# TensorE waits for the ones at the sum of squares, and runs twelve products of zeros first

## The chip, the cores and the metric

One core of one Trainium2 chip runs the whole program. The metric is device time in microseconds for one execution. A run of a kernel is one execution, and the medians below are over three of them.

## The reference, cut to what matters

One layer of a decoder trunk is computed for 256 prompt tokens and 8 sample tokens together, 264 in all, in float32: a half-step feed-forward network, a mixer (RWKV-7 time mixing beside dilated window attention), and a second half-step network. The part that the change touches is the start of the first network:

```python
def rms_norm(x, g):
    xf = f32(x)
    y = xf * lax.rsqrt(jnp.mean(xf * xf, axis=-1, keepdims=True) + NORM_EPS)
    return (y * f32(g)).astype(x.dtype)

def swiglu_half_ffn(x, norm_g, w_in, w_out):
    h = rms_norm(x, norm_g)
    gate, up = jnp.split(h @ w_in, 2, axis=-1)
    return 0.5 * ((jax.nn.silu(gate) * up) @ w_out)
```

D_MODEL is 2048 and D_FF 5632.

## The kernel before, in words

Activations lie with features on the partitions: x is 16 tiles of 128 features by 264 tokens. Weights come in half blocks `raw` of 128x1024, 8 tiles of 128x128, through a ring of four slots. Each float32 matrix product is made of three faster ones: a value is split into a rounded high part and the rest, and the products high by high, high by low and low by high are summed (lines 267, 268 and 269 of `products`). So a half block is 8 x 3 = 24 products of 264 columns, and a block is two half blocks.

The splitting is the other engines' work. For weights ScalarE makes `whi` (`split_hi`, line 234) and VectorE makes `wlo` (`split_lo`, line 240); for activations ScalarE makes `hhi` (line 297) and VectorE `hlo` (line 303). The root mean square isn't applied to x before the product. Its reciprocal `rstd` is multiplied into the results as they leave their banks (`leave`, line 426 and on), so the products of the first blocks start before the sum of squares is known.

The order at the start is written out by hand for each engine:

- SyncE issues the gains, then the four quarters of x with the first two half blocks of weights between them, then `ones` (line 1579), then the other weights (line 1590). A half block is loaded when VectorE has made `wlo` from the one that was in its slot.
- ScalarE makes `hhi` of tiles 0 to 3, `whi` of half block 0, `hhi` of tiles 4 to 11, `whi` of half block 1, `hhi` of tiles 12 to 15, `whi` of half block 2, the squares of two quarters of x, `whi` of half blocks 3 and 4, and the squares of the other two. From half block 4 on a `whi` also waits for TensorE to be done with the slot.
- VectorE follows with `hlo` and `wlo` in the same order. After `wlo` of half block 4 it adds up the squares (`x_squares_dve`, lines 318, 320 and 322) into `acc`, which is the first half of the tile `pst`, and only then goes on with `wlo` of half block 5.
- TensorE waits for `ones` first of all, then takes the half blocks in order. A half block waits for its `wlo`, and each tile of the first block for its `hlo`. After three blocks (half blocks 0 to 5) `sums_pe` multiplies `ones` by `acc` into bank 7 (line 344), a product of plain float32. ScalarE takes the root of it (line 348), VectorE the reciprocal (line 352), and the first results can leave their banks.

Bank 7 and `pst` have no other use before that sum. Results of blocks take banks 0 to 3 in turn.

Of the kernel before, what the change touches and what calls it, by code (L numbers as in the profile page):

```python
# [26 lines left out]
P = 128  # L27
SEQ, DEC = 256, 8
T = SEQ + DEC
# [34 lines left out]
BODY = 4  # L64
HALF = 8 * P
AUX = 4


PHASES = []
# [102 lines left out]
def build(nc, ins, outs, side, xs):  # L172
    with ExitStack() as ctx:
# [5 lines left out]
        def sb(name, shape, dt=F32):  # L179

            at = at_free[0]
            at_free[0] = at + -(-4 * int(np.prod(shape[1:])) // 32) * 32
            return put(name, at, shape[1:], dt)

        def sem(name):
            return ctx.enter_context(nc.semaphore(name))
# [11 lines left out]
        banks = [ctx.enter_context(nc.psum_tensor(f"bank{i}", [P, 512], F32)) for i in range(8)]  # L198
# [5 lines left out]
        pst = sb("pst", [P, 2, T])  # L204
# [7 lines left out]
        gains_in, ones_in = sem("gains_in"), sem("ones_in")  # L212
# [5 lines left out]
        evac = sem("evac")  # L218
        silu_done = sem("silu_done")
        mid_done = sem("mid_done")  # L220
        xsq_done, xsum_done = sem("xsq_done"), sem("xsum_done")
        sq_done, ssum_done, ss_done, root_done, hhi_done, h_done = map(
            sem, ("sq_done", "ssum_done", "ss_done", "root_done", "hhi_done", "h_done"))
        stored = sem("stored")
# [1 line left out]
        act, dve, pe = nc.scalar, nc.vector, nc.tensor  # L226
# [9 lines left out]
        def split_lo(u, i, n):  # L236

            s = u % RING
            dve.wait_ge(hi_done, u + 1 + 2 * BODY * i)
            dve.tensor_tensor(wlo[:, s, 0:n], raw[:, s, 0:n], whi[:, s, 0:n].bitcast(F32),  # L240
                              ALU.subtract).then_inc(lo_done, 1)
# [41 lines left out]
        def x_ready(eng, r, n, i=0):  # L283

            if r == 0:
                eng.wait_ge(x_in[n // 4], 16)
            else:
                eng.wait_ge(evac, BANKS + FIRST[last_out[r - 1]] + n + 1 + BODY * i)
# [10 lines left out]
        def h_dve(r, n, i=0):  # L299

            m = n + BODY * i
            dve.wait_ge(hhi_done, DT * r + m + 1)
            dve.scalar_tensor_tensor(hlo[:, m], x[:, m], gained(r, n, i), hhi[:, m].bitcast(F32), ALU.mult,  # L303
                                     ALU.subtract).then_inc(h_done, 1)
# [33 lines left out]

        def sums_pe(r):
            if r == 0:  # L340
                pe.wait_ge(xsum_done, 1)
            else:
                pe.wait_ge(ssum_done, (DT - 1) * r)
            pe.matmul(banks[7][:, 0:T], ones[:], acc, start=True, stop=True).then_inc(ss_done, 1)
# [10 lines left out]
        def ffn_pe(f, r):  # L355
            for q, kt in enumerate(FFN_PARTS):
                first = q == 0
                pairs = (FT if f == 2 else 0) + sum(FFN_PARTS[:q])

                def hidden_there(k):  # L360
                    if k == 0 or k >= kt - 2:
                        pe.wait_ge(mid_done, pairs + max(k + 1, kt - 2))

                def up_down(n, i):
                    products(f"ffn{f}_in{q}", n, i, [(result(f"ffn{f}_in{q}", n), DT, hhi, hlo)],
                             h_there(r) if n == 0 and first else None)
                    if n == 2 and first:
                        sums_pe(r)
                walk(pe, f"ffn{f}_in{q}", up_down, BODY if first else 0)
                walk(pe, f"ffn{f}_out{q}", lambda n, i: products(  # L370
                    f"ffn{f}_out{q}", n, i, [(result(f"ffn{f}_out{q}", n), kt, mhi, mlo)],
                    hidden_there if n == 0 else None))
# [163 lines left out]

        A4 = banks[AUX:AUX + 4]

# [712 lines left out]
        def mix_pe():  # L1251
            for n in range(3):
                products("lora", n, 0, [(result("lora", n), DT, hhi, hlo)], h_there(1) if n == 0 else None)
                if n == 0:
                    sums_pe(1)
# [315 lines left out]
        @block.sync  # L1571
        def _(sp):
            sp.dma_start(xin_gains[:], ins["gains"]).then_inc(gains_in, 16)
            for q in range(4):
                sp.dma_start(x[:, 4 * q:4 * q + 4], ins["x"][:, 4 * q:4 * q + 4]).then_inc(x_in[q], 16)
                if q < 2:
                    sp.dma_start(raw[:, q], w[q * P * HALF:(q + 1) * P * HALF].rearrange("(p n) -> p n", p=P)
                                 ).then_inc(landed[q], 16)
            sp.dma_start(ones[:], ins["ones"]).then_inc(ones_in, 16)
            for name, n, kt in PHASES:  # L1580
                b0 = FIRST[name]
                at = OFFSET[b0] * P * P
                cols = kt // 2 * P
                src = w[at:at + n * P * kt * P].rearrange("(u p n) -> u p n", p=P, n=cols)

                def load(k, i):
                    u = 2 * b0 + k
                    if u >= RING or not isinstance(i, int):
                        sp.wait_ge(lo_done, u - RING + 1 + RING * i)
                    sp.dma_start(raw[:, u % RING, 0:cols], src[k + RING * i]).then_inc(landed[u % RING], 16)  # L1590
                first = RING if b0 == 0 else 0
                for k in range(2, first):
                    load(k, 0)
                loops = (2 * n - first) // RING
                if loops:
                    with sp.Fori(0, loops) as i:
                        for k in range(RING):
                            load(first + k, i)
                for k in range(first + RING * loops, 2 * n):
                    load(k, 0)  # L1600
            for m in range(DT):
                sp.wait_ge(evac, BANKS + NBLK - DT + m + 1)
                sp.dma_start(outs["y"][:, m], x[:, m]).then_inc(stored, 16)
            sp.wait_ge(stored, 16 * DT)
# [16 lines left out]

        @block.vector
        def _(_dve):
            dve.memset(eps[:, 0:1], EPS)
            dve.memset(eps[:, 1:2], LN_EPS).then_inc(evac, BANKS)
            dve.wait_ge(gains_in, 16)
            for u, tiles in enumerate((range(4), range(4, 12), range(12, DT))):
                for n in tiles:
                    x_ready(dve, 0, n)
                    h_dve(0, n)  # L1630
                split_lo(u, 0, HALF)
            ffn_dve(1, 0)
            mix_dve()
            ffn_dve(2, 2)

        @block.tensor
        def _(_pe):
            pe.sem_inc(half_done, 1)
            pe.wait_ge(ones_in, 16)
            ffn_pe(1, 0)  # L1640
            mix_pe()
            ffn_pe(2, 2)
# [99 lines left out]
```

## Time and profile before

| what | us |
|---|---|
| timed runs, median of 3 | 2375.39 |
| timed runs, lowest and highest | 2370.84 and 2375.87 |
| the profiled execution, its own time | 2369.65 |
| the profiled execution, its span from first to last instruction | 2367.8 |

The trace is of the profiled execution, so durations and instants are those of the 2369.65 us run; it lies 5.74 us below the median of the timed ones. An instant is counted from the start of the span.

### The profile page before, as it was taken

Reading aid. Unit: us, or ns where it says so; the run is one execution under the profiler, and the core shown is the slowest. Engines: PE = TensorE matmul, PEld = TensorE weight load, DVE = VectorE, ACT = ScalarE, POOL = GpSimd, SP = SyncE. Lnnn points to the kernel's source line nnn. Section 1 sums busy time; section 2 is a strip of 40 time slices with the busy share of each in tenths; the row PEclk is TensorE's granted clock in tenths of the full one; section 3 lists DMA queues with packets and bytes.
Section 4 is the critical chain, followed back from the end, with each engine's and each line's share of the span. In section 5 each row is a group of like instructions: output and inputs, shape, how many; then the busy total and the mean of one; then the engine's idle time right before and its main releaser. Section 6 shows DMA issues by size and latency. Waiting matters only on the chain.

```text
span 2367.8 us, 57851 instructions
## 1 busy us (share of the span) xinstructions
PE 2340.5 (99%) x23317; PEld 2311.3 (98%) x23317; DVE 1457.0 (62%) x1997; ACT 984.3 (42%) x1264; POOL 83.1 (4%) x137
## 2 busy tenths in 40 slices
PE   7999999999999999999899999999999999999999
PEld 7999999999999999999899999999999999999999
DVE  6555455555557578677667676766555555545554
ACT  5333334333334544565222336544433334333333
POOL 0000000000002100000000000120000000000000
PEclk9999999999999999999999999999999999999999
DMA  6666566555555845434333636655555555555555
GB/s 236 201 225 210 182 218 241 184 180 183 181 168 174 287 160 180 136 133 158 117 107 105 214 120 189 231 180 184 181 183 179 182 182 182 182 179 179 184 169 170
DMA packets 123043, 428.28 MB, mean 181 GB/s; under 512 B 14344, under 2 KB 20616, under 8 KB 122000
## 3 DMA queue, kind: packets, MB, share of 16 engines
q1 hardware_dynamic: 117504, 393.49, 50.2%
q0 software_dynamic: 5392, 32.63, 4.2%
q8 instruction: 117, 1.92, 0.3%
q14 instruction: 30, 0.25, 0.0%
HBM read 415.20 MB, written 21.33 MB: 184 GB/s over the span
## 4 chain that ended last, share of the span: by engine, by line
PE 94%; DVE 2%; ACT 1%; issue 1%; DVEq 1%; DMA 0%; ACTq 0%; SPq 0%
PE bank L267 30%; PE bank L268 29%; PE bank L269 29%; PE bank L1230 3%; DVE wlo L240 1%; ACT whi L234 1%; DMA x<-in_x 0%; PE bank L1414 0%; PE bank L1549 0%; DVE cum L1081 0%; PE bank L1364 0%; PE bank L1272 0%; PE bank L1340 0%; ACT rkv L666 0%; PE bank L1565 0%
## 5 line engine op out<-in xcount | busy, mean ns | idle before, releaser
L240 DVE TENSOR_TENSOR wlo<-raw,whi 128x1024 fp32r<-128x1024 f32 (+3 forms) x794 | 913.9, 1155 | 616.4 <-ACT whi L234 613.9
L267 PE MATMUL bank<-hhi,whi 128*128 128x264 f32 x4048 | 1166.5, 288 | 13.2 <-DVE hlo L303 12.5
L234 ACT ACTIVATE whi<-raw 128x1024 fp32r<-128x1024 f32 (+3 forms) x794 | 792.8, 1001 | 895.8 <-PE bank L269 874.3
L268 PE MATMUL bank<-hlo,whi 128*128 128x264 f32 x4048 | 1150.6, 284 | 0.0
L269 PE MATMUL bank<-hhi,wlo 128*128 128x264 f32 x4048 | 1149.2, 284 | 0.0
L267 PEld LDWEIGHTS bank<-hhi,whi 128*128 128x128 f32 x4048 | 765.9, 189 | 24.4 <-DMA ones<-in_ones 12.5
L268 PEld LDWEIGHTS bank<-hlo,whi 128*128 128x128 f32 x4048 | 766.4, 189 | 0.9
L269 PEld LDWEIGHTS bank<-hhi,wlo 128*128 128x128 f32 x4048 | 762.5, 188 | 0.0
L267 PE MATMUL bank<-mhi,whi 128*128 128x264 f32 x1408 | 399.5, 284 | 0.0
L269 PE MATMUL bank<-mhi,wlo 128*128 128x264 f32 x1408 | 398.9, 283 | 0.0
L268 PE MATMUL bank<-mlo,whi 128*128 128x264 f32 x1408 | 398.9, 283 | 0.0
L268 PEld LDWEIGHTS bank<-mlo,whi 128*128 128x128 f32 x1408 | 265.3, 188 | 0.0
L267 PEld LDWEIGHTS bank<-mhi,whi 128*128 128x128 f32 x1408 | 265.2, 188 | 0.0
L269 PEld LDWEIGHTS bank<-mhi,wlo 128*128 128x128 f32 x1408 | 264.0, 188 | 0.0
L381 ACT ACTIVATE silu<-gated 128x264 f32<-128x264 f32 x88 | 37.3, 424 | 203.7 <-DVE gated L426 203.7
L442 DVE SCALAR_TENSOR_TENSOR x<-bank,x 128x264 f32 (+1 forms) x96 | 41.5, 433 | 58.9 <-PE bank L269 58.9
L267 PE MATMUL bank<-mghi,whi 128*128 128x264 f32 x256 | 72.6, 284 | 0.0
L268 PE MATMUL bank<-mglo,whi 128*128 128x264 f32 x256 | 72.5, 283 | 0.0
L269 PE MATMUL bank<-mghi,wlo 128*128 128x264 f32 x256 | 72.5, 283 | 0.0
L426 DVE TENSOR_TENSOR gated<-bank,rstd 128x264 f32<-128x264 f32 x88 | 38.1, 433 | 48.0 <-PE bank L269 47.9
L297 ACT ACTIVATE hhi<-x,gains 128x264 fp32r<-128x264 f32 (+1 forms) x48 | 23.4, 512 | 75.8 <-DVE x L1035 39.2
L303 DVE SCALAR_TENSOR_TENSOR hlo<-x,gains,hhi 128x264 fp32r<-128x264 f32 (+1 forms) x48 | 32.3, 695 | 32.4 <-ACT hhi L297 32.3
(266 smaller groups left out, 1660.9 us busy)
## 6 DMA issues: line engine op xcount, KB each, us to landing
raw<-in_weights SPq DMA_DIRECT2D x666, 512.0 KB, 3.3
raw<-in_weights SPq DMA_DIRECT2D x64, 384.0 KB, 3.0
out_skv<-in_cache POOLq DMA_DIRECT2D x16, 512.0 KB, 3.8
raw<-in_weights SPq DMA_DIRECT2D x32, 256.0 KB, 3.0
raw<-in_weights SPq DMA_DIRECT2D x32, 192.0 KB, 2.5
side<-stg POOLq DMA_DIRECT2D x18, 132.0 KB, 3.6
gates<-side POOLq DMA_DIRECT2D x1, 2376.0 KB, 14.9
x<-in_x SPq DMA_DIRECT2D x4, 528.0 KB, 7.0
```

The source lines that it names most:

```text
L234: act.activation(whi[:, u % RING, 0:n], raw[:, u % RING, 0:n], ACT.Copy).then_inc(hi_done, 1)
L240: dve.tensor_tensor(wlo[:, s, 0:n], raw[:, s, 0:n], whi[:, s, 0:n].bitcast(F32), ALU.subtract).then_inc(lo_done, 1)
L267: pe.matmul(bank[:, 0:T], hi, xhi[:, k], start=(k == 0), stop=False)
L268: pe.matmul(bank[:, 0:T], hi, xlo[:, k], start=False, stop=False)
L269: mm = pe.matmul(bank[:, 0:T], lo, xhi[:, k], start=False, stop=(k == kt - 1))
L297: act.activation(hhi[:, m], x[:, m], ACT.Copy, scale=gained(r, n, i)).then_inc(hhi_done, 1)
L303: dve.scalar_tensor_tensor(hlo[:, m], x[:, m], gained(r, n, i), hhi[:, m].bitcast(F32), ALU.mult, ALU.subtract).then_inc(h_done, 1)
L381: act.activation(silu[:, n // 2 % 2], gated[:, n // 2 % 2], ACT.Silu).then_inc(silu_done, 1)
L426: dve.tensor_tensor(gated[:, slot], result(name, n)[:, 0:T], rstd[:], ALU.mult).then_inc(evac, 1)
L442: dve.scalar_tensor_tensor(x[:, m], result(out, n)[:, 0:T], 0.5, x[:, m], ALU.mult, ALU.add).then_inc(evac, 1)
L1230: return pe.matmul(A4[bank][half(p ^ to), C * j:C * j + C], lhs(j, p ^ frm), rhs(j, p ^ frm), start=first is None or (first and j == 0), s ...
```

## The change

Three things. TensorE's wait for `ones` goes from the head of its program to the first `sums_pe`, in front of the wait for the added squares. VectorE begins with a memset of `acc`, 128x264 zeros in float32, and counts it in a new semaphore `zero_done`. TensorE waits for that and runs twelve products of these zeros, 128x128 by 128x264 in plain float32, into bank 7, ahead of all its other work.

```diff
+WARM = 12
...
         def sums_pe(r):
             if r == 0:
+                pe.wait_ge(ones_in, 16)
                 pe.wait_ge(xsum_done, 1)
...
         def _(_dve):
+            dve.memset(pst[:, 0], 0.0).then_inc(zero_done, 1)
             dve.memset(eps[:, 0:1], EPS)
             dve.memset(eps[:, 1:2], LN_EPS).then_inc(evac, BANKS)
             dve.wait_ge(gains_in, 16)
...
         def _(_pe):
             pe.sem_inc(half_done, 1)
-            pe.wait_ge(ones_in, 16)
+            pe.wait_ge(zero_done, 1)
+            for _ in range(WARM):
+                pe.matmul(banks[7][:, 0:T], pst[:, 0, 0:P], pst[:, 0], start=True, stop=True)
             ffn_pe(1, 0)
```

## Rows read from the trace of the kernel before

**Rows 1.** The page's first part: busy time of the engines and share of the span.
```profile
PE 2340.5 (99%) x23317; PEld 2311.3 (98%) x23317; DVE 1457.0 (62%) x1997; ACT 984.3 (42%) x1264; POOL 83.1 (4%) x137
```
**Rows 2.** Busy time by stage: stage, length, engines, PEclk (granted), DMA share, GB/s.
```profile
12.50:18.15 5.65, 5.65 (x25) 5.65 (x26) 4.76 (x8) 5.65 (x10) 0.00 (x0) 1.00 0.68 262
18.15:32.56 14.41, 14.41 (x120) 14.41 (x120) 11.82 (x11) 9.27 (x9) 0.00 (x0) 1.00 0.54 177
```
**Rows 3.** The same of PE alone, single microseconds of the mixer: PE, PEclk, DMA.
```profile
945.00:946.00 1.00, 0.11 (x13) 1.00 0.01 4
...
1127.00:1128.00 1.00, 0.00 (x0) 0.75 0.92 332
...
1132.00:1133.00 1.00, 1.00 (x7) 0.50 0.00 0
...
1134.00:1135.00 1.00, 1.00 (x8) 0.84 0.00 0
```
**Rows 4.** The chain of waits, first 60 us: start, length, what.
```profile
3.10 7.83 DMA x<-in_x
...
12.50 0.59 PE bank L267
...
32.73 0.45 PE bank L344 x2
```
**Rows 5.** The tile `ones`: its transfer, who waited for it, time to landing.
```profile
L1579 SPq DMA_DIRECT2D ones<-in_ones x1: 633/633/633, 4.5 to 4.5; - x1
...
  PEld bank L267: 12.5, 1
...
DMA to landing us min/median/max: 7.9/7.9/7.9
```
**Rows 6.** VectorE in order of time: start, length, instructions, idle before them.
```profile
8.62 1.23 DVE L240 TENSOR_TENSOR wlo<-raw,whi 128x1024 fp32r<-128x1024 f32 x1 [0.34 <-ACT whi L234]
9.76 3.52 DVE L303 SCALAR_TENSOR_TENSOR hlo<-x,gains,hhi 128x264 fp32r<-128x264 f32 x8
13.66 1.23 DVE L240 TENSOR_TENSOR wlo<-raw,whi 128x1024 fp32r<-128x1024 f32 x1 [0.38 <-ACT whi L234]
...
16.42 1.22 DVE L240 TENSOR_TENSOR wlo<-raw,whi 128x1024 fp32r<-128x1024 f32 x1
19.13 2.36 DVE L240 TENSOR_TENSOR wlo<-raw,whi 128x1024 fp32r<-128x1024 f32 x2 [1.49 <-ACT whi L234]
21.41 3.92 DVE L318 TENSOR_TENSOR sq<-sq 128x1056 f32<-128x1056 f32 x3
...
26.18 0.43 DVE L322 TENSOR_TENSOR pst<-sq 128x264 f32<-128x264 f32 x1
26.53 3.49 DVE L240 TENSOR_TENSOR wlo<-raw,whi 128x1024 fp32r<-128x1024 f32 x3
```
**Rows 7.** A memset in the mixer, line 925: durations in ns, shape.
```profile
L925 DVE MEMSET qd<- x1: 378/378/378, 923.5 to 923.5; 128x384 f32 x1
```
**Rows 8.** ScalarE in order of time.
```profile
5.91 1.73 ACT L297 ACTIVATE hhi<-x,gains 128x264 fp32r<-128x264 f32 x4 [3.67 <-DMA x<-in_x]
...
10.95 1.73 ACT L297 ACTIVATE hhi<-x,gains 128x264 fp32r<-128x264 f32 x4 [0.74 <-DMA x<-in_x]
...
18.05 1.99 ACT L234 ACTIVATE whi<-raw 128x1024 fp32r<-128x1024 f32 x2
```
**Rows 9.** TensorE in the mixer in order of time, the two longest gaps there.
```profile
1122.59 0.27 PE L1230 MATMUL bank<-rkv 64*64 64x64 f32 x2 [2.22 <-DVE ak L1132]
...
1130.13 0.37 PE L1230 MATMUL bank<-rkv 64*64 64x64 f32 x2 [5.56 <-issue]
```
**Rows 10.** TensorE's product records in order of time: half 5, the sum, half 9.
```profile
29.66 0.28 PE L267 MATMUL bank<-hhi,whi 128*128 128x264 f32 x1
...
32.56 0.61 PE L344 MATMUL bank<-pst,ones 128*128 128x264 f32 x2
...
41.84 0.39 PE L267 MATMUL bank<-hhi,whi 128*128 128x264 f32 x1
```

More of the change, by code:

```diff
@@ L220, in build @@
         mid_done = sem("mid_done")
-        xsq_done, xsum_done = sem("xsq_done"), sem("xsum_done")
+        xsq_done, xsum_done, zero_done = sem("xsq_done"), sem("xsum_done"), sem("zero_done")
         sq_done, ssum_done, ss_done, root_done, hhi_done, h_done = map(
```

## The prediction

> **What bounds the kernel now.** I read the page's first part first: TensorE (PE) is busy 2340.5 us of a span of 2367.8 [rows 1]. So a gain has to come out of the 27.3 us in which PE does nothing, or out of the stretches in which its products run slowly. Next the busy time by stage [rows 2]: the reader should divide. From 12.5 to 18.15 us PE does 25 products in 5.65 us, 0.22 us each; from 18.15 to 32.56 it does 120 in 14.41 us, 0.12 each. The products are the same, so PE begins at half speed and comes to full speed at about 18.1 us. The granted-clock column reads 1.00 in both stretches, but this is the pace that goes with a granted 0.50 elsewhere: 7 product records in one microsecond at 0.50 [rows 3], the 1.2 GHz level, against 2.4 GHz later.
>
> The chain of waits then says what the first 12.5 us hang on: x arriving, and the first product at 12.50 [rows 4]. The view of the tile `ones` corrects it: `ones` is issued at 4.5 us, takes 7.9 us to land, so it is there at 12.4, and PE's first weight load waited 12.5 us for it [rows 5]. Its own operands were there earlier: the first `wlo` ends at 8.62 + 1.23 = 9.85 us [rows 6]. So the wait removed is worth 12.5 - 9.9 = 2.6 us at the first product, and the slow pace is worth up to 25 x 0.10 = 2.5 us more. The question is how much of these 5.1 us is left when VectorE (DVE) and ScalarE (ACT) set the pace of what PE eats.
>
> **The change part by part.**
>
> *The memset.* A 128x384 fill takes 0.38 us [rows 7], so one of 128x264 takes less; I take 0.28. It is ahead of `eps` and of the increments that ACT waits for. ACT then waits until 5.91 us for x [rows 8], and DVE's next work starts after ACT's, so it costs nothing; without that cover 0.28 us. PE starts its twelve products at about 0.85 + 0.28 + some handing over, 1.3 us.
>
> *The twelve products.* They are plain f32, and the trace has such a product: the sum of squares is two records, 0.45 us together at full clock [rows 4]. At the low clock it is between 0.45 x 0.22 / 0.12 = 0.83 and 0.90. How long PE stays low after it starts is bounded by two rows: 5.65 us at the start [rows 2], and 4.2 us in the mixer, from the restart at 1130.13 to about 1134.3 [rows 3, 9]. With 4.2: 4.7 products low and 7.3 at 0.45 end at 8.8 us. With 5.65: 6.3 low and 5.7 at 0.45 end at 9.5. Both are before 9.9, so they cost nothing. If zeros did not raise the clock at all, twelve take 10.0 to 10.8 us and end at 11.3 to 12.1, in front of the real work. I take 9.5.
>
> *The first half block.* PE waits for nothing but its data now. A half block is 24 products, 8 tiles times 3, 2.9 us at full clock. Half 0 starts at 9.91. Tiles 0 to 3 end at 11.36. DVE writes the eight `hlo` tiles from 9.76 at 0.43 us apart [rows 6], the fourth of them at 11.5, so tiles 4 to 7 follow without a stop: end 12.8. In the kernel before that point is near 17.9.
>
> *What is late next.* The gain of 5.1 us is now handed to the supply. Half 1 needs the second `wlo`, 13.66 + 1.23 = 14.89 [rows 6], 14.95 at PE: PE idles 2.1 us, and has given that much back. It ends at 17.85. Half 2 needs 17.64, half 3 20.36, half 4 21.49: all there when PE comes, so PE goes 17.85, 20.75, 23.65, 26.55. Half 5 needs the `wlo` that DVE makes after its additions of the squares: they run from 21.41 to 26.6, and the next `wlo` is 26.53 + 1.23 = 27.76 [rows 6]. PE waits there 1.26 us, from 26.55 to 27.81. Nothing in that DVE row depends on PE: its work is unbroken from 19.13, released by ACT's `whi` at 18.05, and ACT has worked on without a pause since x arrived at 10.95 (six rows of it, of which the first and the last stand) [rows 8]. So the start of half 5 is set by x, ACT and DVE, and it is 27.81 whatever PE's clock or the wait for `ones`. In the kernel before half 5 starts at 29.66 [rows 10]. **The sum is 29.66 - 27.81 = 1.85 us.**
>
> *Whether it lasts.* The sum of squares follows at 30.7 instead of 32.56 [rows 10]; the wait for `ones` that now stands there was met 18 us before, so it and the product and the square root behind it lose nothing. The root, the reciprocal and the next `whi` and `wlo` are a chain from that sum and move with it; PE's small stop at 41.84 [rows 10] is the end of that chain and moves too. Halves 6 and 7 have their `wlo` by 30.0, when PE is in half 5. After this PE has hardly an idle moment, so 1.85 us should arrive at the end.
>
> *A rule against this.* After the 2.22 us gap at 1120.4 us no low clock follows; the 5.56 us gap before 1130.13 brings 0.50 [rows 3, 9]. My timeline has waits of about 0.4 to 1.1, 2.1 and 1.26 us, none longer than the one that did no harm, so I keep full clock. The Trainium skill, page TensorE: Matmul & The Clock Gate, section Loop structure matters more than you think, says that a wait for transfers between bursts of matmuls lets TensorE go cold; by that rule the sum would be the 0.55 to 1.25 us of the second rival. The trace agrees with it for the 5.56 us gap and not for the 2.22 us one.
>
> **The sum against the times.** The profiled execution took 2369.65 us: it would become 2367.8. The three timed runs have their median at 2375.39, 5.74 us above the profiled one, and span 5.0 us among themselves, so the forecast for a median like it is 2375.39 - 1.85 = **2373.5 us**, 0.08% less. About 0.2%, 4.75 us, is what a measurement of this kernel can tell from no change.
>
> **The rivals.**
>
> *Zeros do not raise the clock.* Then half 0 starts at 11.3 to 12.1 and runs low, and everything after is as before but 0.4 to 1.2 us earlier: 2374.2 to 2375.0. No row shows a product of zeros, and that is all that speaks for it; against it, both starts of PE that the rows show came to full pace within 5.65 us [rows 2, 3].
>
> *The clock is raised and falls again in the 2.1 us wait before half 1.* Half 1 from 14.95 at 0.22 us: if low lasts 5.65 us, it ends at 20.2, and halves 2 to 5 at 23.3, 26.2, 29.1, 32.0, against 32.56: 0.55 us left, 2374.8. If low lasts 4.2 us, 18 or 19 products are low, half 5 ends at 31.3: 1.25 us, 2374.1. For it: three gaps follow on each other. Against it: the 2.22 us gap [rows 9].
>
> *TensorE is never held by half 5.* If DVE's additions came later or went faster, PE would go on from 26.55: gain 3.1 us, 2372.3. Against it: their order on DVE is not touched, and there is no idle time ahead of them.
>
> *A clock fall more: slower.* PE in the mixer goes through stretches near the edge, as 945 to 946 us with 11% busy and still 1.00 [rows 3]. All its later work comes 1.85 us sooner, and which gap just drops the clock can change. A fall lasts about 6.8 us, from 1127.5 to 1134.3 [rows 3]; over dense products that is 6.8 x (1 - 0.12 / 0.22) = 3.1 us. Then 2373.5 + 3.1 = 2376.6, slower by 0.05%; it decides as soon as one such gap falls that did not, and two of them pass 0.2% nearly. By the same price one fall fewer gives 2370.4, a gain of 0.21%.
>
> **How the numbers follow.** The forecast with 1.85 us has 0.55. Zeros without effect 0.10; falling again at the start 0.10; never held 0.05; one fall more 0.08; one fall fewer 0.08; two falls more, or anything else in that direction, 0.04. Only the fall fewer, and the few microseconds that runs of one kernel lie apart, reach 0.2% faster: 0.11. Slower by 0.2%: two falls and the same spread, 0.05. Within: 0.84. The range takes in the cases at 2370.4 to 2376.6, which makes its upper end 2376.8; below, it is opened to 2367.0, since the profiled execution of the kernel before lies 5.7 us under the median and the same 1.85 us less would be 2367.8. The forecast's own range, for a median like the one before, is 2372.3 to 2374.2.
>
> **What would show each step.** In the profile of the changed kernel: 24 records of zeros from about 1.3 us, the first ones 0.4 us apart or more and the last ones about 0.22; the first `whi` product at about 9.9 with 0.12 us to the next; PE idle until about 14.95; PE waiting about 1.3 us for DVE's `wlo` before half 5, at about 27.8; the sum of squares at about 30.7; from there rows 1.85 us earlier than before. The prediction is wrong if DVE's additions do not start near 21.4, if PE's products are still 0.22 us apart after 9.9, or if the granted clock in the mixer has another number of low stretches than before, one of which is that of 1127 to 1134 us [rows 3].

## The result and the profile after

The changed kernel takes 2361.66 us (median of 7 runs, 2358.67 to 2372.22); the kernel before took 2370.84 us beside it (7 runs, 2368.22 to 2377.3). The ratio is 0.9963, 95% interval 0.995 to 0.9977: 0.37% or about 9 us faster, where 0.08% and 1.85 us were forecast. The time lies below the range, and the forecast of no measurable change is wrong. Part of the distance in microseconds is only that the median of before, from three runs 2375.39, is 2370.84 from seven; in the ratio, the forecast was 0.9992.

The profiled execution of the changed kernel is its longest run: 2372.22 us, when the other six lie between 2358.67 and 2361.83. Its start can be read; for the later stages a second profile of the unchanged code, 2363.91 us long, is read beside it. It is called the second profile below.

The page's first part, which answers [rows 1], and the row of instruction traffic from its list of DMA queues (packets, MB, share of 16 engines' span):
```profile
span 2370.3 us, 57900 instructions
...
PE 2352.3 (99%) x23341; PEld 2320.5 (98%) x23341; DVE 1456.6 (61%) x1998; ACT 983.6 (41%) x1264; POOL 83.1 (4%) x137
...
q8 instruction: 117, 1.92, 0.3%
```
The products and the weight loads have grown by 24 each, DVE by the memset. These 48 instructions look like nothing; the last row, which the page of before has with the same numbers, says why they are not. The instructions themselves are brought by DMA, in packets of 1.92 MB / 117, about 16 KB each.

The start, TensorE in order of time in the changed kernel (start, length, what, idle before it and what ended that), against [rows 2, 4, 10]:
```profile
1.21 8.29 PE L1644 MATMUL bank<-pst 128*128 128x264 f32 x24 [1.21 <-DVE pst L1626]
9.83 0.36 PE L268 MATMUL bank<-hhi,whi 128*128 128x264 f32 x1 [0.33 <-issue]
10.03 0.28 PE L269 MATMUL bank<-hlo,whi 128*128 128x264 f32 x1
10.15 0.29 PE L270 MATMUL bank<-hhi,wlo 128*128 128x264 f32 x1
...
14.84 0.39 PE L268 MATMUL bank<-hhi,whi 128*128 128x264 f32 x1 [1.87 <-DVE wlo L241]
...
27.71 0.39 PE L268 MATMUL bank<-hhi,whi 128*128 128x264 f32 x1 [0.99 <-DVE wlo L241]
...
30.73 0.61 PE L346 MATMUL bank<-pst,ones 128*128 128x264 f32 x2
```
The reader should take the starts one after another. The zeros fill 1.21 to 9.50 us. The first real product is at 9.83, not 12.50, the next at 10.03, and from there they follow 0.12 us apart. Half 1 waits for its `wlo` until 14.84, half 5 for its until 27.71, and the sum of squares starts at 30.73 instead of 32.56: 1.83 us gained, 1.85 in the prediction's sum.

How long the gain lasts, a row of ScalarE in the mixer begins to show, in the kernel before:
```profile
803.09 0.42 ACT L680 ACTIVATE lora<-lora 64x264 f32<-64x264 f32 x1
```
and in the changed kernel:
```profile
801.10 0.42 ACT L682 ACTIVATE lora<-lora 64x264 f32<-64x264 f32 x1
```
At 800 us it is 1.99 us. Laid beside each other product by product, the two executions keep this distance until 812 us. Then both profiles of the change lose it again. At 819 us TensorE waits for ScalarE's `wlog`, a low clock follows, and by 825 us the first profile has fallen back by 6.1 us against the profile before, from 1.99 us ahead to 4.14 behind; the second falls back by 4.2 us, from 2.45 ahead to 1.73 behind. So in these two executions the gain of the start doesn't reach the end.

Nearly all that the second profile gains by its end, it gains at a single place behind that. [Rows 9] show a stop of 5.56 us before 1130.13 us, and [rows 3] the 0.50 clock behind it. Here is the chain of waits of the kernel before at that place (start, length, what):
```profile
1122.46 0.14 issue
1122.59 1.98 PE bank L1230 x120
1124.57 5.56 issue
1130.13 0.49 PE bank L1230 x8
1130.62 0.52 PE bank L267
```
and in the second profile of the changed kernel:
```profile
1124.51 0.14 issue
1124.65 2.09 PE bank L1232 x128
1126.74 0.32 PE bank L268
```
The burst is one block of 128 product records, lines 1486 and 1487 of the kernel before, and the waits for its operands all stand ahead of it. It starts 2.06 us later in the second profile than before. Before, TensorE stopped after 120 of them, in the middle, for 5.56 us in which it waited for nothing that the profile shows ("issue"); after, it runs all 128 in one piece. A stop inside such a burst cannot be a tile. At 1136 us the second profile is 5.6 us ahead: it has gained 7.6 us here, the 5.56 us of the stop and 2.1 us behind it. What is left of such stops is short, as the waits of TensorE in the second profile show (us in total, times, longest us):
```profile
PE bank L1388 <- issue: 1.6, 1, 1.6
PE bank L1232 <- issue: 1.5, 4, 0.7
```

What TensorE stood for is seen in the DMA queues. In the kernel before, GpSimd issues its load of the states:
```profile
1119.69 0.56 POOL L632 DMA_DIRECT2D sst<-in_swkv  x1 [158.37 <-DVE obl L978]
```
It is 2 MB and takes 10.6 us to land. The queues of that kernel between 1121 and 1127.7 us (packets, MB, share of 16 engines):
```profile
q0 software_dynamic: 123, 1.83, 84.0%
q1 hardware_dynamic: 47, 0.13, 4.9%
```
and between 1127.7 and 1129:
```profile
q0 software_dynamic: 47, 0.31, 61.1%
q1 hardware_dynamic: 7, 0.03, 6.3%
q8 instruction: 1, 0.02, 4.4%
```
No instruction packet moves until the load is nearly through; one does then, and TensorE goes on at 1130.13. In the second profile of the changed kernel the load is issued at
```profile
1121.75 0.56 POOL L634 DMA_DIRECT2D sst<-in_swkv  x1 [158.38 <-DVE obl L980]
```
and between 1121 and 1122.5 us, ahead of its first packets, the queues moved
```profile
q1 hardware_dynamic: 80, 0.27, 68.7%
q8 instruction: 1, 0.02, 3.8%
```

So the theory that the experiments have to test is this. **The stream:** the change pushes everything behind it 48 instructions further along TensorE's program. At 0.12 us a product, each with its weight load, 48 instructions are 24 products or 2.9 us of work, so the piece of program that the burst needs is asked for 2.9 us earlier against the work, ahead of the load and not behind it. The 5.56 us stop goes, and with it the stretch of low clock behind it (about 2 us). **The rivals:** the zeros keep the clock up, or the earlier start itself shifts the mixer past the collision.

### The profile page after: what moved, and what is told of

Same layout as the page of the kernel before. It is cut to its first block, busy times and chain, and to the rows that moved or that the text cites. A ratio compares the mean times of both kernels' runs of the same rounds, so it can differ in the third digit from the quotient of the medians.

```text
span 2370.3 us, 57900 instructions
## 1 busy us (share of the span) xinstructions
PE 2352.3 (99%) x23341; PEld 2320.5 (98%) x23341; DVE 1456.6 (61%) x1998; ACT 983.6 (41%) x1264; POOL 83.1 (4%) x137
## 3 DMA queue, kind: packets, MB, share of 16 engines
q8 instruction: 117, 1.92, 0.3%
## 4 chain that ended last, share of the span: by engine, by line
PE 93%; DVE 2%; ACT 2%; DMA 1%; issue 1%; DVEq 1%; SPq 0%; ACTq 0%
PE bank L268 30%; PE bank L269 29%; PE bank L270 29%; PE bank L1232 3%; DVE wlo L241 1%; DMA raw<-in_weights 1%; ACT whi L235 1%; PE bank L1416 0%; DMA x<-in_x 0%; PE bank L1551 0%; PE bank L1366 0%; PE bank L1274 0%; PE bank L1342 0%; PE bank L1359 0%; PE bank L1567 0%
## 5 line engine op out<-in xcount | busy, mean ns | idle before, releaser
L268 PEld LDWEIGHTS bank<-hhi,whi 128*128 128x128 f32 x4048 | 765.6, 189 | 15.4 <-issue 7.2
```

Of the source, the lines that this page charges most:

```text
L268: pe.matmul(bank[:, 0:T], hi, xhi[:, k], start=(k == 0), stop=False)
```

## The experiments

All are timed in five rounds beside the kernel before on the same chip; ratios are to that, with their 95% interval.

**1. The kernel before once more, and 2. the changed kernel once more.** No edit in either.

> The kernel before, unchanged, to see each run's mean granted clock beside its time. Theory S (only the start counts: 1.85 us): times as before, about 2370, and mean clock near that of its profile, 0.996. Theory F (TensorE's instructions arrive late at one place of the mixer, a gap of 5.56 us at 1124 us, and a low clock of 6.8 us follows it): the gap is there again at the same product of the same burst, in every run, and no run is below about 2366. Theory C (chance: how many low stretches of the clock a run meets in the mixer): clock spread from 0.994 to 0.999 and time falling by about 2.4 us per 0.001.

> The changed kernel, unchanged, for a second trace and more pairs of time and clock. S: ratio to the kernel before 0.999. F: ratio 0.996 to 0.997, no gap of 5 us in the mixer, and mean clock near 0.998 in most runs. C: ratio anywhere between 0.995 and 1.001, following the clock.

The first: 2370.25 against 2370.98 us, 0.9998 (0.9989 to 1.0007). A second profile of that code has the stop again, at the same product and a little shorter, 4.2 us:
```profile
PE bank L1230 <- issue: 6.5, 6, 4.2
```
The second: 2363.82 us, 0.996 (0.9946 to 0.9973), and no stop. So the gain is reproduced, and the stop belongs to the program, not to one execution.

**3. The wait moved, no zeros.**

```diff
         def sums_pe(r):
             if r == 0:
+                pe.wait_ge(ones_in, 16)
                 pe.wait_ge(xsum_done, 1)
...
             pe.sem_inc(half_done, 1)
-            pe.wait_ge(ones_in, 16)
             ffn_pe(1, 0)
```

> The wait for the ones goes to the sum of squares, but no memset and no products of zeros. S: half 5 still waits for VectorE until 27.8 us, so the whole 1.85 us or up to 0.2 less is there: ratio 0.9992. F: the same 0.9992, because TensorE's program is no longer than before and the gap near 1122 us stays. If the zeros matter for themselves, ratio 0.999 to 1.000 here and the rest only with them.

2368.62 us, 0.9991 (0.9982 to 1.0). TensorE's product records at the start and in the mixer:
```profile
28.11 0.39 PE L267 MATMUL bank<-hhi,whi 128*128 128x264 f32 x1 [1.00 <-DVE wlo L240]
...
1121.38 0.27 PE L1231 MATMUL bank<-rkv 64*64 64x64 f32 x2 [2.24 <-DVE ak L1133]
...
1128.64 0.37 PE L1231 MATMUL bank<-rkv 64*64 64x64 f32 x2 [5.29 <-issue]
```
Half 5 starts at 28.11 instead of 29.66, so most of the gain of the start is made without any zeros, and the stop is 5.29 us long: an earlier start alone does not pass the collision, because the load moves with it (issued at 1118.48). The time, 2.36 us less with an interval that reaches up to no change, is what the start is worth.

**4. and 5. Forty-eight instructions more and nothing else.** In 4 the wait at the head of TensorE's program is repeated; in 5 another one, which is met early, stands in front of it.

```diff
-            pe.wait_ge(ones_in, 16)
+            for _ in range(97):
+                pe.wait_ge(ones_in, 16)
```

```diff
             pe.sem_inc(half_done, 1)
+            for _ in range(96):
+                pe.wait_ge(evac, BANKS)
             pe.wait_ge(ones_in, 16)
```
Two waits share one instruction: the profile counts 57899 instructions in each, against 57851 before, 48 more.

> The kernel before with 48 more instructions at the head of TensorE's program that only repeat the wait for the ones, as many as the twelve products add; nothing else. S: ratio 1.000, the start is unchanged. F: the instructions of the mixer's burst lie elsewhere in the stream, the 5.56 us gap is gone or moved, ratio 0.996 to 0.998. C: 1.000 within the spread of the clock.

> The kernel before with 48 more instructions at the head of TensorE's program, put ahead of the wait for the ones: they repeat a wait that is met at 0.9 us, so they should be over at about 6 us (the run with the padding behind the ones cost 5.4 us for 48) and the first product stays at 12.5. No product of zeros, no change at the start. F: the gap of 4.4 to 5.6 us in the mixer and most of the low clock behind it go, 5.5 to 7 us in all: ratio 0.997 to 0.998. S and C: 1.000.

Number 4: 2369.09 us, 0.9989 (0.9977 to 1.0002). The start was expected unchanged and is not; the repeated waits run only after the ones have landed, and the first product comes 5.37 us late:
```profile
17.87 0.56 PE L267 MATMUL bank<-hhi,whi 128*128 128x264 f32 x1 [17.87 <-DVE wlo L240]
```
The sum of squares starts 4.5 us late, at 37.09 instead of 32.56, and still the kernel is not slower, because the stop is gone:
```profile
PE bank L1230 <- issue: 0.6, 2, 0.4
```
Number 5 does it without that cost: 2364.42 against 2371.89 us, 0.9967 (0.9955 to 0.9978). Its rows of TensorE are the cleanest of the study:
```profile
12.38 0.56 PE L267 MATMUL bank<-hhi,whi 128*128 128x264 f32 x1 [12.38 <-DVE hlo L303]
...
31.96 0.61 PE L344 MATMUL bank<-pst,ones 128*128 128x264 f32 x2
...
1124.09 0.27 PE L1230 MATMUL bank<-rkv 64*64 64x64 f32 x2 [2.21 <-DVE ak L1132]
```
The start is that of the kernel before but for 0.6 us, no product of zeros is there, the ones are waited for as ever, and the burst has no stop. Its load of the states is issued at 1121.20; between 1120 and 1121.6 us the queues moved
```profile
q8 instruction: 1, 0.02, 3.6%
```
Laid beside the profile before, this one is 1.5 us behind when the burst begins and 6.1 us ahead at 1136 us: the same 7.6 us as in the change. And the load is issued 2.9 us ahead of the burst here as in the kernel before (1119.69 and 1122.59), in the second profile of the change and in experiment 3, so the place of the work against the load is not what differs. Forty-eight idle instructions give nearly the whole gain of the change. This decides against the zeros' clock and against the earlier start as the cause of the larger part.

**6. The zeros alone.** The wait for the ones goes back to the head, behind the zeros.

```diff
             if r == 0:
-                pe.wait_ge(ones_in, 16)
                 pe.wait_ge(xsum_done, 1)
...
                 pe.matmul(banks[7][:, 0:T], pst[:, 0, 0:P], pst[:, 0], start=True, stop=True)
+            pe.wait_ge(ones_in, 16)
             ffn_pe(1, 0)
```

> The twelve products of zeros as in the change, but TensorE still waits for the ones behind them, before its first real product. S: half 0 starts at 12.5 us at full clock, the five halves before half 5 end at 27.0, half 5 waits for VectorE until 27.8 as in the change: the 1.85 us is there, so the wait's place adds nothing. With F (48 more instructions) 1.85 + 5.5 to 7 us, ratio 0.996 to 0.997, the same as the change; without F 0.999.

2363.21 us, 0.9962 (0.9949 to 0.9975). The first product is at
```profile
12.00 0.39 PE L268 MATMUL bank<-hhi,whi 128*128 128x264 f32 x1 [2.34 <-DVE hlo L304]
```
at full pace, and the sum at 30.30: with the clock up, the moved wait is worth nothing more at the sum. The stop is absent.

**7. Two zeros in place of twelve,** 8 instructions in place of 48, about 0.5 us of dense work:

```diff
-WARM = 12
+WARM = 2
```

> The change with two products of zeros in place of twelve: 8 more instructions instead of 48. S: half 0 starts at 9.9 us at the low clock, the halves before half 5 still end by 27.8, so the start gains 1.85 us as with twelve: ratio 0.9992. F: with 8 instructions the fetch for the burst at 1122 us is still asked for after the bulk load, the gap is back: 0.999. If the zeros help by the clock they bring, 0.996 to 0.997 is not reached either, but then the gap should be gone.

2370.23 us, 0.9987 (0.9974 to 1.0001), with an unusual spread: three of eleven runs at 2361.41 to 2365.14, eight at 2368.26 to 2376.5. The profiled one, 2361.89, is among the three; in it the load was issued at 1119.51, the instruction packet was served at 1119.66, still ahead of the load's first packet at 1120.88, and there is no stop. The expectation was a stop as before. A reading that fits is that eight instructions put the fetch on the edge, where an execution goes one way or the other; that the eight long runs had the stop is inferred, as none of them has a profile.

**8. The load later, TensorE's program untouched.** GpSimd is made to wait for work that ends behind the burst.

```diff
             gp.wait_ge(prep, RT)
+            gp.wait_ge(vb_out, 1)
             gp.dma_start(sst[:], ins["swkv"]).then_inc(sst_in, 16)
```

> The kernel before, where GpSimd issues the 2 MB load of the sample state only after ScalarE has emptied the banks of the burst at 1122 us; TensorE's program and the start are as before. F, with the bulk load as what the instructions stand behind: the gap of 4.4 to 5.6 us is gone without any change of TensorE's instructions, ratio 0.997 to 0.998 (less if VectorE then waits for the state). If the gap comes from the place in the stream alone and not from the load, the gap stays: 1.000.

2369.0 against 2371.89 us, 0.9984 (0.9975 to 0.9993). GpSimd and TensorE in that kernel:
```profile
1128.30 0.56 POOL L633 DMA_DIRECT2D sst<-in_swkv  x1 [167.12 <-ACT bt L771]
```
```profile
1126.14 0.27 PE L1231 MATMUL bank<-rkv 64*64 64x64 f32 x2 [1.72 <-issue]
```
The stop shrinks from 5.56 to 1.72 us, after the same 120 records, with not one instruction of TensorE's changed: 3.8 us of it come from what GpSimd issues there, which is the load of 2 MB and two stores behind it that move along, of 0.26 MB together. The other 1.72 us are there without them. Only 0.16% is left at the end, less than the 0.2 to 0.3% expected. That trace has another stop, of 2.16 us at 1314.63 us, where a store of 2 MB had been issued 2.2 us before, and a low clock behind it. So this one confirms the cause of most of the stop, and not the price.

**9. The wait moved and 48 idle instructions: the change without its zeros.**

```diff
             if r == 0:
+                pe.wait_ge(ones_in, 16)
                 pe.wait_ge(xsum_done, 1)
...
-            pe.wait_ge(ones_in, 16)
+            for _ in range(97):
+                pe.wait_ge(evac, BANKS)
```

> The wait for the ones moved to the sum of squares, and 48 more instructions at the head of TensorE's program that repeat a wait met at 0.9 us; no product of zeros at all. TensorE comes to its first half block at about 6 us, waits for VectorE until 9.9 and runs low until about 15. F and S together: 1.85 us at the start and 5.5 to 7 us in the mixer, ratio 0.996 to 0.997, the same as the change. If the zeros give anything by the clock they bring, this stays above the change's ratio by that much: 1 us is 0.0004.

2360.81 against 2369.83 us, 0.9963 (0.9951 to 0.9976), the ratio of the change to the last digit, without one product of zeros. Its half 5 starts at 27.49 us. As the version with the two suspected gains and nothing else, it was also the best candidate for beating the change; it equals it.

**10. Eight zeros,** 32 instructions:

```diff
-WARM = 12
+WARM = 8
```

> The change with eight products of zeros, 32 more instructions. F: dense products take 0.06 us an instruction, so the fetch that 0 instructions put at about 1122.1 us and 48 at 1119.2 is asked for at about 1120.2, ahead of the bulk load at 1121.1 us: no gap in any run, ratio 0.996 to 0.997, unlike two products, where gap and no gap came in turns. If twelve matter by what they do for the clock, it lies between 0.9987 and 0.996.

2362.31 us, 0.9969 (0.9959 to 0.998), no stop. Its trace also has the prediction's second rival in it. TensorE's clock falls behind the wait before half 1, which ends at 14.52 us (stage, length, PE, PEclk, DMA share, GB/s):
```profile
14.50:15.00 0.50, 0.48 (x4) 1.00 0.52 205
15.00:16.00 1.00, 1.00 (x8) 0.62 0.36 98
16.00:17.00 1.00, 1.00 (x7) 0.50 0.93 356
```
That wait is 2.15 us long. In the first profile of the change the wait in the same place was 1.87 us, in the second 1.91, and the second kept its clock:
```profile
15.00:16.00 1.00, 1.00 (x11) 1.00 0.53 119
```

**11. VectorE's additions of the squares behind the `wlo` of half 5 and 6,** so that half 5 is not held.

```diff
-                    elif n == 0 and r == 0:
+                    elif n == 1 and r == 0:
                         x_squares_dve()
```

> The change, and VectorE splits half blocks 5 and 6 before it adds up the squares instead of behind. S: TensorE's wait of 1.28 us before half 5 goes, half 5 starts near 26.5, the sum of squares waits for the additions until about 29.0, when half 5 is at its end (29.4): another 1.3 us, ratio 0.9955 to 0.9960, and the sum near 29.4 us. If the sum comes too late, TensorE waits there and the gain is less; over 1.3 us lost if VectorE's reciprocal is then late for the banks.

2361.38 us, 0.9966 (0.9955 to 0.9978): no better than the change, where 1.3 us more were expected. Half 5 is no longer held, but the clock fell behind the wait of 2.35 us before half 1, to 0.50 from 16 to 18 us, and TensorE came late by that. VectorE waits for ScalarE's `whi` of half 5 instead, the additions start at 25.02 and not 21.31 and end at 30.23, and TensorE runs without a stop up to the sum of squares at
```profile
30.86 0.61 PE L346 MATMUL bank<-pst,ones 128*128 128x264 f32 x2
```
So this trace doesn't price the freed half 5 by itself. At full clock the sum could not have come before 30.23 us, 0.5 us less than in the change, so most of the 1.3 us was not to be had.

**12. One whole packet of instructions more.** Sixty-four small products of zeros, four instructions each, make 256. In the dense products of the kernel before, one packet comes at 462.5 us and the next at 477.5, 15.0 us later, and at 0.12 us for a product and its weight load 256 instructions take 15.4 us; so 256 should be one packet of TensorE's. If it is the place in the stream that counts, the stop has to come back.

```diff
-WARM = 12
+WARM = 64
...
-                pe.matmul(banks[7][:, 0:T], pst[:, 0, 0:P], pst[:, 0], start=True, stop=True)
+                pe.matmul(banks[7][0:C, 0:C], pst[0:C, 0, 0:C], pst[0:C, 0, 0:C], start=True, stop=True)
```

> The change with 64 small products of zeros, 64x64 by 64x64, in place of twelve of 128x128 by 128x264: 256 more instructions for TensorE. A fetch in the trace is 16384 bytes, which at 64 bytes is 256 instructions, so if the place of the burst within a fetch decides (F), everything lies as in the kernel before and the gap of 4 to 6 us near 1122 us is back: start 1.85 us better or up to 0.5 less, ratio 0.999. If instead more instructions at the head, or zeros ahead of the data, help as such, ratio 0.996 to 0.997 as with twelve and no gap.

2373.66 against 2370.7 us, 1.001 (1.0 to 1.0019). The chain of waits has the stop back, after the same 120 of 128 records:
```profile
1126.30 1.98 PE bank L1232 x120
1128.27 5.02 issue
1133.29 0.49 PE bank L1232 x8
```
and no instruction packet between 1120 and 1131 us, one between 1131 and 1133. The start missed its expectation: the small products took 13.91 us and did not bring the clock up:
```profile
1.21 13.91 PE L1644 MATMUL bank<-pst 64*64 64x64 f32 x128 [1.21 <-DVE pst L1626]
15.06 0.59 PE L268 MATMUL bank<-hhi,whi 128*128 128x264 f32 x1
```
That makes this start 1.7 us later than before (the sum of squares is at 34.25), which is most of why the kernel is slower and not equal. As the clock was not raised here, the return of the stop alone would also fit the zeros' clock as the cause; experiment 5, without any zeros, has ruled that out. Together the two say that the place in the stream counts: 48 idle instructions take the stop away, and 256 leave it at the same record.

The packets themselves bear the theory out. Of the 19 between 50 and 815 us, the median comes 3.45 us earlier in experiment 5 than in the kernel before, where the products come 0.60 us earlier: a lead of 2.85 us, where 48 instructions make 2.9. Here the packets are 1.59 us later and the products 1.57, so there is no lead at all. And in the five traces that stop after 120 records (the two of the kernel before, experiments 3, 8 and 12) TensorE goes on 1.2 to 1.5 us after the end of one instruction packet.

## Why the prediction was wrong

**The memset and the twelve products, as time at the start: right.** (The prediction read the slow pace off 7 records in a microsecond at 0.50 [rows 3]; that count takes in records that overlap, and it is 8 at 0.84. The starts, 0.22 us apart from 1131.16 us on, are what carries the reading.) The memset took 0.28 us, as taken; the zeros started at 1.21 us and ended at 9.50, as predicted, ahead of the first data.

**The first half block and what is late next: right.** First product 9.83 (9.91 predicted), half 1 at 14.84 (14.95), half 5 held by VectorE's `wlo`, with 0.99 us of idle time in its row (1.26), until 27.71 (27.81), the sum at 30.73 (30.7). The additions of the squares started at 21.31 us, not moved by anything that TensorE does, and so they set half 5.

**"Whether it lasts": right up to 812 us, and wrong behind.** The offset was still 1.99 us at 800 us, and both profiles of the change gave it back at 819 us. The step that said "After this PE has hardly an idle moment, so 1.85 us should arrive at the end" took every later stop as given. The failed step is one with it: *the twelve products* were costed as time ahead of the data, "so they cost nothing", and as nothing else. That they are also 48 instructions in a stream that is fetched in pieces was not counted. What they did there is the larger part of the result: experiment 5, which adds only that, is 0.33% faster, and experiment 3, which makes only the start, 0.09% (interval 0 to 0.18%). Their sum is 0.42%, against 0.37% for the change, within the intervals.

The size of that part follows from rows. The stop of 5.56 us goes. Behind it the low clock lasts from the restart at 1130.13 to about 1134.3 us, and by the prediction's own price for it that is 4.2 x (1 - 0.12 / 0.22) = 1.9 us; the rest of its 6.8 us falls into the stop itself. That is 7.5 us, and the second profile gained 7.6 us at this place. The second profile as a whole is 5.74 us shorter than the profile before, as its start's gain was lost at 819 us. With the 1.85 us of the start the sum is about 9.4 us, and 9.2 were measured between the medians; that the executions without a profile kept the start's gain is not shown.

The prediction had the row in its hands. [Rows 9] show `[5.56 <-issue]` beside `[2.22 <-DVE ak L1132]`: one names a tile, the other names nothing. They were compared for their length, to judge the clock, and the question of what the longer one waited for was not asked. The rival "a clock fall fewer", at 2370.4, came nearest; it priced the low clock of that place and left the stop ahead of it standing, and the stop is the larger part.

**The rivals.** *Zeros do not raise the clock* is refuted: real products ran 0.12 us apart from 10.03 us on. *Falls again before half 1* was not so in the two profiles of the change, with waits of 1.87 and 1.91 us, but is in experiments 10 and 11, with 2.15 and 2.35; experiment 6 kept its clock over a wait of 2.34 us before half 0, so the length alone doesn't decide it. The Trainium skill, page TensorE: Matmul & The Clock Gate, section Loop structure matters more than you think, says that a long wait for a DMA between matmuls leaves TensorE cold: the two traces with the fall agree with it, the other three don't. *Never held by half 5* is refuted by the row at 27.71, and experiment 11, which freed it, was not faster.

On the cause itself there is a rule that the stop can be held against. The traces show packets of about 16 KB, that 256 instructions of padding bring the stop back, and that at one place of the program TensorE stood for 5.56 us. The Trainium skill, page Runtime: NRT & Kernel Launch, section Instruction fetch mechanics, says the same of the unit, blocks of 16 KiB or 256 instructions that the sequencer asks for while the current one runs, and calls the price of a boundary mostly hidden. The trace agrees with "mostly": from 40 to 800 us, in the kernel before, the list of TensorE's waits is empty while packets come. It was not so where 2 MB of data stood in front, and 1.72 us of the stop were there even without them (experiment 8).

**What stays open.** That the late packet is TensorE's own is inferred, from where TensorE stops and goes on and from how the packets move with its instructions; the queue's row does not name an engine, and 117 packets of 256 instructions are 29952, fewer than the 57900 that ran, so the record of them seems to have holes. Why 1.72 us of the stop are left when the load is out of the way was not tried. The longest run of the change had a stop of 2.82 us at 819 us, where TensorE waited for ScalarE's `wlog`, which had waited for a weight load under way since 801.30, and a low clock after it:
```profile
PE bank L1359 <- ACT wlog L688: 2.8, 1, 2.8
```
The second profile has it with 2.0 us, experiments 6 and 9 with 1.8 and 1.1, and no profile of the kernel before has it; why these weights land late was not tried. It decides whether the gain of the start is kept.

## What to carry to other kernels

A stop marked as waiting for nothing, in the middle of a burst whose operands are all there, should be asked about first: look at the instruction queue in that stretch and at what bulk transfer stands in front of it. Instructions are traffic too, so an edit that adds or removes a few dozen at the head of TensorE's program moves its later fetches against the data transfers, and its effect has to be told from what the edit was for by a control that adds as many idle instructions and nothing else. The gain found here is a coincidence of this program and this load: 48 instructions took the collision away, 256 brought it back.

## What the runs showed of the hardware

- An instruction packet that met the 2 MB load of the states came only when 1.8 MB or more had moved on the load's queue, and TensorE stood 4.2 to 5.6 us. It went on 1.2 to 1.5 us after the packet's end.
- A wait that is already met is not free on TensorE: 48 instructions of two waits each, run after the ones had landed, delayed the first product by 5.37 us, about 0.11 us an instruction.
- Products of 128x264 zeros bring the clock up: the first of the 24 records start 0.44 us apart, the last 0.22, all in 8.29 us, and the real products behind run 0.12 us apart. 128 records of 64x64 over 13.91 us did not; the real products behind them ran 0.22 us apart until 18.8 us.
- The granted-clock column reads 1.00 throughout the first microseconds, also from 3 to 6 us, where TensorE made 8 records in 3.00 us, 0.375 each:
```profile
3.00:6.00 3.00, 3.00 (x8) 1.00 0.96 308
6.00:9.80 3.80, 3.50 (x14) 1.00 1.02 412
```
Before the first rise the pace has to be read, not the column.
